# Expert weights of a two-layer hybrid block with MoE: 16 KB and 8 KB runs a partition instead of 2 KB and 4 KB

**Profile.** One profiled execution on the slowest core, in us unless ns is written; L12 is line 12 of the kernel. 1 busy time (PEld: TensorE's weight loads), 2 busy tenths in 40 slices (PEclk: granted clock), 3 DMA queues, 4 the chain that ended last, 5 costly groups with the idle time before them and its releaser, 6 DMA issues.

```text
span 1502.0 us, 18376 instructions
## 1 busy us (share of the span) xinstructions
PE 1165.8 (78%) x6726; PEld 721.8 (48%) x6727; DVE 488.0 (32%) x996; ACT 348.0 (23%) x698; POOL 162.4 (11%) x188
## 2 busy tenths in 40 slices
PE   1698989789994699798988168899895678796780
PEld 0476854334443356465554058775443445453450
DVE  0652334665343122122121483025634111121112
ACT  1422122434211122122211231214431111121111
POOL 2100000000101110110011231500001101010001
PEclk9898999889996799999999568999996889898895
DMA  9615499971736499999998352155006699999962
GB/s 304 227 49 190 163 307 312 269 221 71 252 115 241 161 354 325 361 316 326 327 318 277 114 151 85 42 187 191 1 3 225 221 356 347 354 345 363 367 233 98
DMA packets 163909, 344.31 MB, mean 229 GB/s; under 512 B 27787, under 2 KB 56537, under 8 KB 157719
## 3 DMA queue, kind: packets, MB, share of 16 engines
q1 hardware_dynamic: 128118, 293.47, 56.5%
q0 software_dynamic: 35744, 50.22, 11.7%
HBM read 315.56 MB, written 27.97 MB: 229 GB/s over the span
## 4 chain that ended last, share of the span: by engine, by line
PE 54%; DMA 20%; DVE 13%; ACT 5%; SPq 4%; issue 4%; POOL 1%; DVEq 0%; POOLq 0%; ACTq 0%
DMA ring<-in_w_up_dram 14%; PE bank L900 14%; PE bank L760 8%; PE bank L850 6%; PE bank L914 5%; PE bank L758 5%; PE bank L802 3%; SPq L628 3%; PE bank L713 3%; PE bank L839 3%; ACT h_tok L1137 3%; PE bank L731 3%; DMA big<-hbuf 2%; DMA ring<-in_w_mod_dram 2%; PE bank L902 1%
## 5 line engine op out<-in xcount | busy, mean ns | idle before, releaser
L900 PE MATMUL bank<-ring,big 128*64 128x256 f32 x1344 | 330.9, 409 | 76.2 <-DMA ring<-in_w_up_dram 73.9
L902 PE MATMUL bank<-ring,big 128*64 128x256 f32 x1344 | 330.9, 409 | 0.0
L900 PEld LDWEIGHTS bank<-ring,big 128*64 128x64 f32 x1344 | 197.6, 149 | 197.7 <-issue 128.7
L902 PEld LDWEIGHTS bank<-ring,big 128*64 128x64 f32 x1344 | 197.6, 149 | 0.0
L760 PE MATMUL bank<-ring_parts,h_t_parts 128*128 128x384 f32 (+3 forms) x512 | 147.5, 368 | 16.6 <-DVE ring_parts L539 7.4
L1198 ACT ACTIVATE big<-bank 64x256 f32<-64x256 f32 x84 | 31.7, 377 | 482.5 <-PE bank L902 482.5
L760 PEld LDWEIGHTS bank<-ring_parts,h_t_parts 128*128 128x128 f32 x512 | 99.0, 202 | 29.4 <-issue 16.7
L731 PE MATMUL bank<-cst,h_tok 128*128 128x128 f32 x368 | 58.5, 311 | 66.8 <-DVE h_tok L1230 44.4
L1137 ACT ACTIVATE h_tok<-bank,stat 128x512 f32<-128x512 f32 (+1 forms) x120 | 72.6, 612 | 160.6 <-DVE stat L1476 135.1
L1681 DVE TENSOR_TENSOR big<-big,bank 64x256 f32<-64x256 f32 x84 | 35.5, 423 | 194.1 <-ACT big L1198 192.8
L802 PE MATMUL bank<-big 64*128 64x512 f32 (+3 forms) x240 | 87.2, 553 | 12.1 <-DVEq L1490 11.1
(11 more groups left out here) (202 smaller groups left out, 1537.4 us busy)
## 6 DMA issues: line engine op xcount, KB each, us to landing
ring<-in_w_gate_dram SPq DMA_DIRECT2D x32, 2048.0 KB, 19.6
ring<-in_w_up_dram SPq DMA_DIRECT2D x32, 2048.0 KB, 23.8
ring<-in_w_mod_dram SPq DMA_DIRECT2D x24, 2048.0 KB, 13.2
ring<-in_w_down_dram SPq DMA_DIRECT2D x16, 2048.0 KB, 22.9
h_t<-in_w_down_dram SPq DMA_DIRECT2D x8, 2048.0 KB, 21.7
h_tok<-in_w_down_dram SPq DMA_DIRECT2D x8, 2048.0 KB, 20.1
big<-hbuf POOLq DMA_DIRECT2D x50, 256.0 KB, 12.8
hbuf<-big POOLq DMA_DIRECT2D x42, 256.0 KB, 12.4
```

The costliest lines, as they stand in the source:

```text
L900: pe.matmul(gu[half][0:64, 0:256], hgt[:, k, :], wg[:, k, cols], start=(k == 0), stop=(k == KD - 1), tile_position=(0, 0))
L902: mm = pe.matmul(gu[half][64:128, 0:256], hgt[:, k, :], wu[:, k, cols], start=(k == 0), stop=(k == KD - 1), tile_position=(0, 64))
```

**Starting point.**

| | before |
|---|---|
| time, median of 3 runs | 1498.27 us (1495.66 to 1500.64) |
| span of the profiled execution | 1502.0 us |
| TensorE matmul busy | 1165.8 us (78%) |
| VectorE busy | 488.0 us (32%) |
| mean granted TensorE clock | 0.885 of full speed |
| moved by the DMA engines | 344.31 MB, 229 GB/s over the span |
| packets of the SyncE queue | 128118, 293.47 MB |

**Computes.**

```python
for e in range(N_EXPERTS):                                    # 16
    hid = jax.nn.silu(h @ w_gate[e]) * (h @ w_up[e])          # (n, 1024) @ (1024, 512), twice
    y = y + (hid @ w_down[e]) * combine[:, e:e + 1].astype(h.dtype)   # (n, 512) @ (512, 1024)
```

**Change tried.** Gate and up: partition p now holds rows 8p to 8p+7, one run of 16 KB. Down: partition p holds rows 2p and 2p+1 of each half of 256 rows, two runs of 8 KB. VectorE's copy of a block's rows reads with a stride of 8 elements, so that chunk k of the transposed rows has the model columns 8p+k, and `turn_hidden` reads every second column of `hid`.

```diff
             def load_weights(l, w, e, v):
 
                 j = ("w_gate", "w_up", "w_down").index(w)
-                s, k = expert_slots(l, v)[j], (8, 8, 4)[j]
-                if isinstance(e, int):
-                    src = io[w][l, e].rearrange("(k p) n -> p k n", p=P)
+                s = expert_slots(l, v)[j]
+                rows_of = io[w][l, e] if isinstance(e, int) else io[w][l, bass.ds(e, 1), :, :].rearrange("e r n -> (e r) n")
+                if w == "w_down":
+
+                    sp.dma_start(expert_weights(s, 4).rearrange("p (a c) n -> p a (c n)", a=2),
+                                 rows_of.rearrange("(a p c) n -> p a (c n)", a=2, c=2)).then_inc(slot_in[s], 16)
                 else:
-                    src = io[w][l, bass.ds(e, 1), :, :].rearrange("e (k p) n -> p (e k) n", p=P)
-                sp.dma_start(expert_weights(s, k), src).then_inc(slot_in[s], 16)
+
+                    sp.dma_start(expert_weights(s, 8).rearrange("p k n -> p (k n)"),
+                                 rows_of.rearrange("(p k) n -> p (k n)", k=8)).then_inc(slot_in[s], 16)
...
                     for k in range(2):
-                        c = 2 * half + k
-                        mm = pe.transpose(ht[half][:, k * BLOCK:(k + 1) * BLOCK], hid[0:BLOCK, c * P:(c + 1) * P],
-                                          ident[0:BLOCK, 0:BLOCK])
+                        mm = pe.transpose(ht[half][:, k * BLOCK:(k + 1) * BLOCK],
+                                          hid[0:BLOCK, 256 * half + k:256 * half + 256:2], ident[0:BLOCK, 0:BLOCK])
...
-                dve.tensor_copy(hg[0:BLOCK, :], hg_ring[0:BLOCK, 0:D]).then_inc(hg_ready[l], 1)
+                by_row = "r (p k) -> r k p"
+                dve.tensor_copy(hg[0:BLOCK, :].rearrange("r (k p) -> r k p", k=KD),
+                                hg_ring[0:BLOCK, 0:D].rearrange(by_row, k=KD)).then_inc(hg_ready[l], 1)
...
-                    dve.tensor_copy(hg[0:BLOCK, :], hg_ring[0:BLOCK, bass.ds(((g + 1) % HG_AHEAD) * D, D)]
+                    dve.tensor_copy(hg[0:BLOCK, :].rearrange("r (k p) -> r k p", k=KD),
+                                    hg_ring[0:BLOCK, bass.ds(((g + 1) % HG_AHEAD) * D, D)].rearrange(by_row, k=KD)
                                     ).then_inc(hg_ready[l], 1)
```

**After the run.** Change in run time: +5.5%.

The changed kernel takes 1585.23 us (1579.18 to 1589.69, 4 runs) against 1499.45 us (1495.66 to 1510.73, 4 runs) before. The ratio is 1.0553, with a 95% interval of 1.0506 to 1.06: it is slower by about 86 us. The profiled execution spans 1577.6 us, 75.6 us more than before.

The account below looks back on a forecast made before the run. The prediction took the weight stream to bound layer 1's expert stage, and TensorE's waits for weights to cost part of layer 0. 1498.3 - 20 - 11 + 1 = 1468 us, with a range of 1447 to 1489 us.

Parts of the forecast that it names:

- The faster stream: Expert weight loads: short runs of 2 and 4 KB hold DMA to 353 GB/s; new loads go at about 383 GB/s.
- 20 us off: Layer 1's expert stage, 1184 to 1440 us: bound by the weight stream, 256 us x (1 - 353/383), 20 us less.
- 11 us off: Layer 0's expert stage: a faster stream takes away about half of TensorE's 21.4 us of waits for weights, 11 us less.
- The other side: Small block reads and stores: long runs hold them up, 42 blocks wait 0.3 us more each, 1510 us; chance 0.06 slower.
- The strides in the copy and the transposes: VectorE's copy, up to twice as long but overlapped: 0 us; strided hid transposes, tens of ns a block: 1 us.

**Why the prediction was wrong.**

**The main cause.** The change made the kernel 86 us slower because the 16 KB packets of the weight loads lengthen GpSimd's store of each block's result, and GpSimd waits for that store before it goes on. It then reads the rows of later blocks late: VectorE waited 213.8 us for rows, and TensorE 127.2 us behind VectorE. The longest store went from 14.9 to 25.2 us, and from the first to the last store the two expert stages took 78.7 us more, while the whole span grew by 75.6 us. When the loop was let go on with one store still under way, the changed kernel took 1498.45 us, the same as before. When each store was cut into two DMAs of 64 partitions, with all its bytes, it took 1455.15 us and the longest store 8.7 us. So the harm needs both the long packets and the one store's form.

**How the store is held up.** Its outer dimension is the two halves of the columns, and the trace fits data on only 2 of the 16 DMA engines, 32 packets of 4 KB on each. Take a store of 24.2 us in layer 1 of the changed kernel, issued at 1416.1 us. Its semaphore was raised 14 times by 1435.7 us, and the last two times at 1440.1 and 1440.3 us. Its first data packet came 4.2 us after the issue. Each data packet took 159 ns, but in each of the two series the next one started only after 462 ns while 8 KB packets of down were being loaded, and after 762 ns when 16 KB packets were. That is one weight packet between every two of the store's. Beside packets of 2, 4 and 8 KB the same steps are 235, 311 and 461 ns in the kernels with those runs. An estimate from these steps is 4.2 us + 32 steps: 11.7, 14.2, 19.0 and 28.6 us with runs of 2, 4, 8 and 16 KB, where the longest stores took 14.9, 16.4, 20.5 and 25.2 us. That the first is low and the last high fits with down, which comes in 4 KB packets in the kernel before and in 8 KB packets in the changed one. The Trainium skill, "DMA: Bandwidth & Descriptors", section "Queues, rings and completion order", says that each engine takes turns between its queues by whole packets; the steps in the trace agree with that.

**The faster stream: right in its rate, only in part in its reason.** The prediction took the 383 GB/s of an early stretch, with the 8 KB runs of w_mod, for the long runs, and put all of the difference from the 353 GB/s of layer 1 down to the short runs. Full engines moved 394 to 396 GB/s in the changed kernel, and 388 to 391 GB/s with the two stores. But with two stores a block the kernel before moved 370 to 380 GB/s with its old loads from 1200 to 1400 us, on average 375 where it had been 353 and where the new loads give 390: more than half of the difference went away with the slow store. TensorE's wait for the up matrix fell from 50.4 to 36.5 us between the two kernels with two stores. The 12.4 us of the changed kernel, against 73.9 us before, is no measure of the stream, since TensorE waited 127.2 us there behind the late rows.

**The sum of 20 and 11 us: the step that failed.** The forecast took 20 us off because the weight stream bounds layer 1's expert stage, and 11 us off because it stands behind half of TensorE's waits for weights in layer 0. It left GpSimd's loop of stores and reads out, though the trace before already showed it: 370.9 us of idle time ahead of the stores that no other engine ended, and 279.0 us of waits for GpSimd's own stores, in 23 of 42 blocks. In layer 0 the stores followed each other every 13.4 us (308.8 us in 23 steps), and one took 12.5 us in the median. So the loop had hardly any slack, although it cost little yet: the looser wait alone took 4 us off the kernel before. A store that took longer then made the loop the bound. The terms themselves were too large as well. With two stores a block the new loads are worth 13.6 us and not 31: from the first to the last store layer 0 took 288.8 us with them and 292.4 us without, layer 1 251.9 and 264.2 us. The two-store form alone took 30 us off the kernel with the old loads (1468.75 us).

**The other side was named, and its price was 0.3 us a block where it was 2.** The prediction's strongest way to a slower kernel was that long runs hold up the small block transfers, at 1510 us. Stores came on average every 14.66 us before and every 16.63 us after (40 steps in the two layers), 1.97 us more a block. The 0.3 us was not worked out from the rows: it had neither the store's own time nor the loop that waits for it. A slower kernel got a chance of 0.06.

**The strides in the copy and the transposes: right in what they cost.** VectorE's copy was counted with 0 us and the transposes of `hid` with 1 us. The copy went from 692 to 1085 ns, within the doubling that was allowed for, and a transpose took 296 ns instead of 240. With both strides and the old loads the kernel took 1500.61 us, ratio 1.0005 (0.9982 to 1.0028). The waits of 213.8 us that stand ahead of this copy in the changed kernel are for rows that arrive late.

**Left open.** The one store has its data on two engines and 448 packets of 8 bytes besides; the two went away together, and what each costs was not tried. Nor was the length of down's packets by itself. A half of each store left out gave 1444.37 us, 11 us less than the two stores; how much of it is the smaller traffic and how much the second DMA's issue was not tried either, nor was the looser wait together with the two stores.

**What to carry to other kernels.**

Before a large stream is given longer packets, look at each small transfer that shares the DMA engines and that an engine waits for in a loop: its time from issue to landing, times the number of turns, is what can grow, and a wait of an engine for its own DMA in every iteration is a sign that it may have no slack. A DMA that keeps the engines busy for only a tenth of their time while it is alone, as the store did here, is worth a look at its outer dimension, and mending that form (here, two DMAs of 64 partitions for one with an outer dimension of 2) was worth 30 us to the kernel before and 130 us to the changed one. When two loops run side by side at nearly the same pace, as the weight stream and the block stores did here, a change to the first is judged by what it does to the second.

**What the runs showed of the hardware.**

- A store of 128 pieces of 2 KB with an outer dimension of 2 landed in 8.3 us at the least and 25.2 us at the most beside 16 KB packets; the same bytes as two DMAs of 64 pieces each in 2.2 us at the least, 8.7 us at the most, each. The one store had 448 packets of 8 bytes beside its data, and the split form took the software queue from 35744 to 17600 packets.
- A packet of 2 KB took 97 ns (21 GB/s an engine), of 4 KB 175 ns, of 8 KB 334 ns and of 16 KB 660 ns (25 GB/s). Most of the gain in rate is there at 4 to 8 KB, while the time for which a packet holds an engine keeps growing with its length.
- Beside such a stream, the store's 4 KB packets of 159 ns followed each other every 235, 311, 461 and 762 ns with weight packets of 2, 4, 8 and 16 KB, and every 155 ns alone.
- VectorE's copy of 64x1024 float32 took 692 ns with adjacent elements, 694 ns with a read stride of 2, 1088 ns with 4 and 1085 ns with 8.
